# Nine normalizations of a two-block model: scale and shift folded into other operations, sums in another order

**Profiler page.** The page is one execution under the profiler, slowest core; times in us unless marked ns, Lnnn a source line. Parts: engine busy times, 40 slices in busy tenths (PEclk is TensorE's granted clock), DMA queues, the critical chain, the costliest instruction groups (busy, mean ns, idle before and its releaser), DMA issues.

```text
span 2516.0 us, 35860 instructions
## 1 busy us (share of the span) xinstructions
PE 2411.1 (96%) x13436; PEld 1926.3 (77%) x13436; DVE 1370.4 (54%) x2000; ACT 1007.1 (40%) x1539; POOL 250.5 (10%) x200
## 2 busy tenths in 40 slices
PE   8999998999999999898999998999999999999998
PEld 6776777888887776777888886777788888788886
DVE  4547666656545447756666544774443446534443
ACT  5535434323235535524323234574332233422333
POOL 0041211000012022302000004011000001000001
PEclk9999898999999999898999997999999999999998
DMA  4210013555422210002555521222222222222222
GB/s 156 82 59 18 19 36 120 196 185 196 148 102 76 82 67 34 18 11 94 197 185 192 177 100 67 68 100 77 93 100 92 96 96 76 72 95 92 100 92 83
DMA packets 68796, 248.33 MB, mean 99 GB/s; under 512 B 7632, under 2 KB 8144, under 8 KB 68688
## 3 DMA queue, kind: packets, MB, share of 16 engines
q1 hardware_dynamic: 68688, 246.85, 28.3%
HBM read 244.72 MB, written 2.10 MB: 98 GB/s over the span
## 4 chain that ended last, share of the span: by engine, by line
PE 85%; DVE 7%; ACT 4%; issue 3%; POOL 1%; DMA 0%; SPq 0%; DVEq 0%; ACTq 0%; POOLq 0%
PE dense L580 24%; PE dense L581 23%; PE dense L582 23%; PE aux L678 2%; PE aux L829 1%; ACT wh L1287 1%; PE aux L800 1%; PE aux L993 1%; PE aux L685 1%; PE aux L907 1%; PE aux L918 1%; DVE wl L1903 1%; PE aux L964 1%; PE aux L816 1%; PE aux L580 1%
## 5 line engine op out<-in xcount | busy, mean ns | idle before, releaser
L580 PE MATMUL dense<-xh,wh 128*128 128x512 f32 x1840 | 733.2, 399 | 25.0 <-DVE wl L1903 10.3
L1287 ACT ACTIVATE wh<-raw 128x1024 fp32r<-128x1024 f32 x346 | 366.7, 1060 | 972.0 <-PE dense L582 964.3
L1903 DVE TENSOR_TENSOR wl<-raw,wh 128x1024 fp32r<-128x1024 f32 x346 | 428.5, 1239 | 550.0 <-ACT wh L1287 548.5
L582 PE MATMUL dense<-xh,wl 128*128 128x512 f32 x1840 | 718.1, 390 | 0.0
L581 PE MATMUL dense<-xl,wh 128*128 128x512 f32 x1840 | 718.0, 390 | 0.0
L580 PEld LDWEIGHTS dense<-xh,wh 128*128 128x128 f32 x1840 | 346.3, 188 | 123.6 <-issue 29.1
L581 PEld LDWEIGHTS dense<-xl,wh 128*128 128x128 f32 x1840 | 346.4, 188 | 73.2 <-issue 4.3
L582 PEld LDWEIGHTS dense<-xh,wl 128*128 128x128 f32 x1840 | 346.1, 188 | 73.5
L580 PE MATMUL dense<-hidh,wh 128*128 128x512 f32 x928 | 368.6, 397 | 4.5 <-DVE hidl L1935 1.9
L581 PE MATMUL dense<-hidl,wh 128*128 128x512 f32 x928 | 367.7, 396 | 0.0
L582 PE MATMUL dense<-hidh,wl 128*128 128x512 f32 x928 | 367.6, 396 | 0.0
(11 more groups left out here) (371 smaller groups left out, 2515.2 us busy)
## 6 DMA issues: line engine op xcount, KB each, us to landing
raw<-stream SPq DMA_DIRECT2D x362, 512.0 KB, 3.4
mraw<-mod_stream SPq DMA_DIRECT2D x96, 512.0 KB, 3.8
x<-x_t SPq DMA_DIRECT2D x4, 512.0 KB, 6.7
y_t<-x SPq DMA_DIRECT2D x8, 256.0 KB, 2.1
cst<-consts SPq DMA_DIRECT2D x1, 993.0 KB, 9.3
band<-bands SPq DMA_DIRECT2D x1, 576.0 KB, 4.3
cond<-c_rows SPq DMA_DIRECT2D x1, 512.0 KB, 10.2
pv_next<-vecs SPq DMA_DIRECT2D x3, 82.5 KB, 4.3
```

The costliest lines, as they stand in the source:

```text
L580: pe.matmul(o, a, h, start=first, stop=False)
L582: return pe.matmul(o, b, h, start=False, stop=last)
L1287: act.activation(wh[:, slot].rearrange("p k m -> p (k m)"), raw[:, slot, :], ACT.Copy).then_inc(hi_done, 1)
L1903: tt(wl[:, slot].rearrange("p k m -> p (k m)"), raw[:, slot, :], wh[:, slot].rearrange("p k m -> p (k m)").bitcast(F32), SUB)\
```

**Old kernel.**

| what | value |
|---|---|
| median of 3 runs | 2514.47 us (2512.3 to 2515.47) |
| the profiled execution | 2517.81 us |
| its span, first to last instruction | 2516.0 us |
| busy: TensorE, its weight loads, DVE, ACT, POOL | 96%, 77%, 54%, 40%, 10% |
| granted clock of TensorE, mean | 0.97 |
| chain that ended last: PE, DVE, ACT, issue, POOL | 85%, 7%, 4%, 3%, 1% |

**Task.**

```python
def layer_norm(x, g, b):
    mu = jnp.mean(xf, axis=-1, keepdims=True)
    var = jnp.mean(jnp.square(xf - mu), axis=-1, keepdims=True)
    return ((xf - mu) * lax.rsqrt(var + LN_EPS) * g + b).astype(x.dtype)

def rms_norm_2(x, g):
    y = xf * lax.rsqrt(jnp.mean(xf * xf, axis=-1, keepdims=True) + EPS)
    return (y * g.astype(jnp.float32)).astype(x.dtype)

def modulate(h, shift, scale):
    return h * (1.0 + scale[:, None, :]) + shift[:, None, :]

# first block, each of 2 layers
x = layer_norm(DEEPNORM_ALPHA * x + mix, ln1_g, ln1_b)                # norms 0, 2
x = layer_norm(DEEPNORM_ALPHA * x + hid @ ffn_w_down, ln2_g, ln2_b)   # norms 1, 3
# second block, layers 0 and 1
h = modulate(rms_norm_2(x, norm_mix_g[i]), sh_m, sc_m)                # norms 4, 6
h = modulate(rms_norm_2(x, norm_ffn_g[i]), sh_f, sc_f)                # norms 5, 7
return rms_norm_2(x, final_norm_g)                                    # norm 8
```

**Change tried.** It does six things. (1) `normal` becomes one DVE operation that multiplies by the row and by the scale vector (`gain`). (2) Shift and rounding become one ACT operation from `nt` into `xh`; `xl` is taken by DVE from `nt`, the shift vector and `xh`. For a layer norm ACT still writes `x` itself, after `xh`. (3) `paired` takes the tiles of norms 0 to 2 in their natural order. POOL's `xl` of tiles 1, 3 and 5 waits for `x` (`n_aff`) in place of `xh`. (4) The sums of norms 0 and 2 are taken in another order, and the last weight preparation of the projection moves behind the last square. (5) The sums of norm 4 go to TensorE tile by tile, without POOL, in another PSUM bank. (6) Small operations on the modulation vectors (`folds`, seven DVE operations, one ACT) move from behind norm 3's tiles to ahead of its statistics; the last two additions of the second block's first projection go ahead of a weight preparation; norm 8 is one DVE operation for each tile, in place.

```diff
-LN_ORDER = (0, 2, 1, 4, 3, 6, 5, 7)
...
+                if k == 4:
+                    for m in range(KT):
+                        pe.wait_ge(sq_ready, 8 * k + m + 1)
+                        add(1, sq[:, m % 2, :], m == 0, m == KT - 1, aux[3])\
+                            .then_inc(sums_tile if m < KT - 1 else sums_pe, 1)
...
+                if k in (0, 2):
+                    pe.wait_ge(n_mul, 8 * k)
+                    pe.wait_ge(bank_free[1], tail)
+                    add(0, x[:, KT - 1, :], True, False)
+                    pe.wait_ge(sums_tile, 7 * k + 9)
+                    add(0, norm_sum[:], False, True)
+                    pe.wait_ge(sq_added, 3 * k + 6)
+                    add(1, norm_sq[:], False, False)
+                    pe.wait_ge(sq_ready, 8 * k + 8)
+                    add(1, sq[:, 1, :], False, True).then_inc(sums_pe, 1)
...
-            def layer_norm(k, g, b, then=None):
+            def layer_norm(k, b, then=None):
...
                     act.wait_ge(n_mul, 8 * k + m + 1)
+                    if then is None:
+                        act.activation(xh[:, m, :], nt[:, m % 2, :], ACT.Identity,
+                                       bias=vec(b, m)).then_inc(xh_ready, 1)
                     act.activation(x[:, m, :], nt[:, m % 2, :], ACT.Identity,
-                                   scale=vec(g, m), bias=vec(b, m)).then_inc(n_aff, 1)
-                    act.wait_ge(n_aff, 8 * k + m + 1)
-                    if then is None:
-                        split_hi(xh[:, m, :], x[:, m, :])
-                    else:
+                                   bias=vec(b, m)).then_inc(n_aff, 1)
+                    if then is not None:
+                        act.wait_ge(n_aff, 8 * k + m + 1)
                         square(then, m)
...
-                        if e:
+                        if e and a < 3:
                             done(pl, C_WO + 4 + a)
                         act.wait_ge(bank_free[e], pl.bank(C_WO + 5 + a, e))
                         square(L * 2, 2 * a + e)
+                done(pl, C_WO + 7)
...
-            def modulated(k, scale, bias):
-                act.wait_ge(fold_ready, 1)
+            def modulated(k, bias):
                 norm_stats(k)
...
-                    act.activation(nt[:, m % 2, :], nt[:, m % 2, :], ACT.Identity,
-                                   scale=scale(m), bias=bias(m)).then_inc(n_aff, 1)
-                    act.wait_ge(n_aff, n0 + m + 1)
-                    split_hi(xh[:, m, :], nt[:, m % 2, :])
+                    act.activation(xh[:, m, :], nt[:, m % 2, :], ACT.Identity,
+                                   bias=bias(m)).then_inc(xh_ready, 1)
...
-                else:
+                elif i < 3:
                     done(pl, s, i)
+                else:
+                    done(pl, s, i, False)
                 act.activation(nt[:, j, :], dbank[j][:], ACT.Identity, scale=scale(m),
                                bias=bias(m)).then_inc(bank_free[j], 1)
+                if i == 3:
+                    prepare(pl, s + 2, i)
...
-            def normal(m):
-                tt(nt[:, m % 2, :], x[:, m, :], aux[4][:], MUL).then_inc(n_mul, 1)
+            def normal(m, gain):
+                stt(nt[:, m % 2, :], x[:, m, :], gain, aux[4][:], MUL, MUL).then_inc(n_mul, 1)
+            def shifted_low(m, shift):
+                stt(xl[:, m, :], nt[:, m % 2, :], shift, xh[:, m, :].bitcast(F32), ADD, SUB)\
+                    .then_inc(xl_ready, 1)
...
                     if m >= 2:
                         dve.wait_ge(n_aff, 8 * k + m - 1)
-                    normal(m)
+                        if xh_at is not None:
+                            dve.wait_ge(xl_ready, xl_at + m - 1
+                                        - sum(1 for t in POOL_LOW if t < m - 1))
+                    normal(m, vec(g, m))
...
             for m in range(KT):
-                if m >= 2:
-                    dve.wait_ge(out_tile, m - 1)
-                normal(m)
+                stt(x[:, m, :], x[:, m, :], vec2("final_g", m), aux[4][:], MUL, MUL)\
+                    .then_inc(out_tile, 1)
...
                 for m in POOL_LOW:
-                    pool.wait_ge(xh_ready, xh_at + m + 1)
+                    pool.wait_ge(n_aff, x_at + m + 1)
```

More of the change, by code:

```diff
@@ L674, in section, with add @@
                             dense(pl, s + j, i, h, l, tiles)
-            def add(n, src, first, last):
+            def add(n, src, first, last, bank=aux[4]):
                 for t in range(BLOCKS):
-                    m = pe.matmul(aux[4][:, 4 * n + t:4 * n + t + 1],
+                    m = pe.matmul(bank[:, 4 * n + t:4 * n + t + 1],
                                   src[:, t * P:(t + 1) * P], const("ones", n=1),
@@ L694, in norm_sums @@
                 centred = tail is not None
+                if k == 4:
[4 more added lines that the diff above has]
+                    pe.wait_ge(n_mul, 8 * k)
+                    pe.wait_ge(stat_ready, k + 1)
+                    rows(aux[4], 2).then_inc(rows_pe, 1)
+                    for _ in range(spare):
+                        pe.matmul(aux[0][:], const("ident"), cst[:, 0:S], start=True, stop=True)
+                    return
+                if k in (0, 2):
+                    pe.wait_ge(n_mul, 8 * k)
+                    pe.wait_ge(bank_free[1], tail)
[6 more added lines that the diff above has]
+                    add(1, sq[:, 1, :], False, True).then_inc(sums_pe, 1)
+                    pe.wait_ge(mean_ready, k + 1)
+                    rows(aux[5], 0).then_inc(mean_pe, 1)
+                    pe.wait_ge(stat_ready, k + 1)
+                    rows(aux[4], 2).then_inc(rows_pe, 1)
+                    for _ in range(spare):
+                        pe.matmul(aux[0][:], const("ident"), cst[:, 0:S], start=True, stop=True)
+                    return
                 parts = ((0, norm_sum[:], x[:, KT - 1, :]),
@@ L1095, in _ @@
                 else:
-                    paired(pl, C_MLA, L * 2, shared_low(13, 3), LN_ORDER)
+                    paired(pl, C_MLA, L * 2, shared_low(13, 3), range(KT))
                 latent_sums(L)
@@ L1133, in _ @@
                         arriving(pl, up, L * 2 + 1, 2 * tiles,
[L1134 removed]
+                                 shared_low(8 + L * 10, L * 6), range(KT))
                     else:
@@ L1885, in _ @@
             norm_stats(8)
-            for m in range(KT):
-                act.wait_ge(n_mul, 8 * norms_scaled(8) + m + 1)
-                act.activation(x[:, m, :], nt[:, m % 2, :], ACT.Copy,
-                               scale=vec2("final_g", m)).then_inc(out_tile, 1)
         @block.vector
@@ L1984, in centred_tiles, with norm_tiles @@
                         dve.wait_ge(xh_ready, xh_at + m + 1)
-                        low(xl[:, m, :], x[:, m, :], xh[:, m, :], xl_ready)
-            def norm_tiles(k, xh_at, xl_at):
+                        shifted_low(m, vec(b, m))
+            def norm_tiles(k, gain, shift, xh_at, xl_at):
                 dve.wait_ge(rows_pe, norms_scaled(k) + 1)
-                normal(0)
+                normal(0, gain(0))
                 for m in range(KT):
@@ L1994, in norm_tiles @@
                             dve.wait_ge(xl_ready, xl_at + m)
-                        normal(m + 1)
+                        normal(m + 1, gain(m + 1))
                     dve.wait_ge(xh_ready, xh_at + m + 1)
-                    low(xl[:, m, :], nt[:, m % 2, :], xh[:, m, :], xl_ready)
+                    shifted_low(m, shift(m))
             for m in range(KT):
@@ L2331, in residual, with folds, fold, gain @@
                         .then_inc(bank_free[s % 2], 1)
+            def folds():
+                dve.wait_ge(mod_out, DEPTH)
+                def fold(dst, l, at, gain):
+                    return stt(small[:, dst, :], mod[:, l, at:at + 8], 1.0, gain, ADD, MUL)
+                def gain(name, l):
+                    return pv2[:, V2[name] + 8 * l:V2[name] + 8 * l + 8]
+                fold(4, 0, 8, gain("mix_g", 0))
+                fold(5, 0, 32, gain("ffn_g", 0))
+                fold(9, 1, 8, gain("mix_g", 1))
+                fold(10, 1, 32, gain("ffn_g", 1))
+                dve.wait_ge(shift_hi, 1)
+                tt(shift_l[:], mod[:, 1, 0:8], shift_h[:].bitcast(F32), SUB).then_inc(shift_ready, 1)
+                tt(small[:, 8, :], mod[:, 0, 16:24], gain("b_out", 0), MUL)
+                tt(small[:, 11, :], mod[:, 1, 16:24], gain("pool_scale", 0), MUL)\
+                    .then_inc(fold_ready, 1)
             for L in range(DEPTH):
@@ L2770, in _ @@
             gated_inputs()
-            for k, ready, value in ((5, xc_ready, 8), (6, n_aff, 48), (8, n_aff, 56)):
+            for k, ready, value in ((5, xc_ready, 8), (6, xl_ready, XL2 + 16), (8, xl_ready, XL2 + 32)):
                 clear_sums(k, ready, value)
```

62 lines of the change are left out of this document (25 added, 37 removed).

**Predicted.** Dense matmuls on TensorE (85% of the chain) bound the kernel; only TensorE's waits or other work can give time. Gains 9.8 + 4.7 + 0.6 + 2.0 + 2.1 + 0.9 = 20.1 us led to 2494.5, range 2488 to 2505.

**After the run.** Run time went down by 0.74%.

The changed kernel takes 2495.07 us (median of 4 runs, 2491.82 to 2499.29) against 2513.86 (2512.3 to 2515.47) of the kernel before: a ratio of 0.9926, with an interval of 0.9907 to 0.9946. On another occasion, with more runs (experiment 12), it was 0.9919 (0.9907 to 0.9932). The forecast was 2494.5. The profiled execution took 2497.81, with a span of 2496.0; the span forecast was 2495.9.

What follows compares the result with a forecast made beforehand.

Steps and rivals of the forecast that it cites:

- Part 1: Sums of norms 0 and 2: inputs early, four sums without a gap; gain 4.9 us each, 9.8 in both.
- Part 2: Tiles of norms 0, 1 and 2: first pairs end sooner by fused operations and natural order; gain 4.7 us.
- The walk through the eight tiles: First pair of norm 0: TensorE's tile starts followed from 2.8 to 14.2 us after `normal`, end at 15.5.
- rival (a): Tiles 1, 3 and 5: POOL's operation takes 1.82, costing 4.8 us, tile gain gone: 2499; chance 0.10.
- The order gives more: First pairs of norms 0 to 2: fused operations gain only 0.2 us on the first tile; natural order gives more.
- Part 3: Norm 3 into norm 4: sums on TensorE instead of POOL, first two or three at full clock; gain 0.6 us.
- Part 4: Tiles of norms 4, 5 and 7: first `xl` earlier; gain 0.5 us in norm 4, 0.75 in the others, 2.0 together.
- Part 5: Norm 5: weight preparation behind the operand gains 0.85 us, square root's table load ahead of the variance 1.3; together 2.1.
- Part 6: The end: ACT's eight output operations go and DVE writes the output; gain 0.9 us, 0.5 if output DMAs limit.
- (b): Low clock takes the sums: norms 0 and 2 gain only 2.7 us each, norm 4 loses 0.6: 2500; chance 0.11.
- (c): Gain absorbed because next chunk's weights are late after each pair: under 9 us left, 2506 to 2514; chance 0.04.
- (d): Slower: clock falls at short waits, stays low through first pairs of norms 0 to 2, 26 us: 2520; chance 0.03.

Runs made afterwards that it cites:

- experiment 12: The changed kernel unaltered, run once more: ratio 0.9919 (0.9907 to 0.9932) to the kernel before.
- experiments 3 and 4: Changed kernel with, singly, old order of norms 0 and 2's sums (ratio 0.9925), or weight preparation back ahead of the last square (0.9914).
- experiment 1: Changed kernel with the tiles of norms 0 to 2 in the old order 0, 2, 1, 4, 3, 6, 5, 7, fused operations kept: ratio 0.9914.
- experiment 11: Changed kernel without the spare matmuls behind the rows of all norms: ratio 0.9927, median 2495.79 us.
- experiment 2: Kernel before with only the tiles of norms 0 to 2 put in natural order: ratio 0.9992 (0.9978 to 1.0006).
- experiment 5: Changed kernel with old order of norms 0 and 2's sums and weight preparation ahead of the last square: ratio 0.9946, median 2502.27 us.

**Why the prediction was right, point by point.**

**Part 1, 9.8 forecast, 8.8 in the first trace, 9.0 on average.** The step was right: inputs early, four sums without a gap, started 0.87 after the dense matmuls (0.8 forecast). The bounds, 2.7 to 6.0 a norm by the clock alone, held all that was seen: 10.4 less 4.6 is 5.8, 10.1 less 6.6 is 3.5. Undone singly, the order costs 3.1 for both norms and the preparation 2.0 at most (experiments 3 and 4), together 9.0: only both hold the first `add` until 3.39, and then all four `add`s run at half.

**Part 2, 4.7 forecast, 4.8 measured.** The walk through the eight tiles was right: starts of 2.71, 4.78 and 7.97 for tiles 0, 1 and 3 against 2.8, 4.9 and 8.1, end 15.4 against 15.5. POOL took 1.29 to 1.30 on each of its tiles in norms 0 to 2, so rival (a) fell. Its one conflict came where it was put: the low part of tile 6, begun 0.42 before POOL's tile 5 was done (403.58 and 1.30), took 0.97 in place of 0.74 and ended 11.65 after `normal` (11.9 forecast). That DVE was held there agrees with the port rule cited from the Trainium skill, SBUF — State Buffer, section "Who interferes with whom". The step that failed is "The order gives more": order and fused operations gave 0.6 to 0.9 each. The prediction compared the end with both against the old end, and never walked the old order with the new operations. That norm 1's half-clock matmuls came from the long wait is not borne out (experiment 1); why the clock fell there in one trace stays open. The 0.5 lost in norm 1's rows is the clock's too: in experiment 12 they took 3.54.

**Part 3, 0.6 forecast, 0.9 measured.** Two `add`s at full and the rest at about half, as put; TensorE became the bound of the sums, as put (ACT waits 0.46 for it).

**Part 4, 2.0 forecast, 2.7 measured.** The step that failed is that the spare matmuls bind norm 4's start. They ended 2.4 after `normal` in place of 3.4 (2.65 long in place of 3.62), and experiment 11 shows that the first tile binds: without them the pair starts at the same 2.34. Norm 4 so gained 0.9 in place of 0.5. "DVE's pace stays" held but for its size: one low part every 1.44 to 1.46, about 0.02 less than the 1.47 of the forecast. Over seven tiles that is the 0.15 by which norms 5 and 7 gained more than 0.75.

**Part 5, 2.1 forecast, 1.5 in the trace.** Both mechanisms are confirmed at their size, 1.34 for the load and 0.92 for the preparation. The difference is the clock in the last sum, which the prediction named as its lower bound.

**Part 6, 0.9 forecast, 1.3 measured**, of which 0.3 is the clock in the sum of norm 8 (experiment 2, without this part, has the same 2.64) and 1.0 the output.

Parts 4 and 6, 3.7 of the 20, were not undone by themselves: they rest on the two traces laid side by side, and on experiment 11 for the start of the pair. The forecast's lower bound of 7.6 counts part 6 at 0.9; with the 0.5 that the prediction gives it at least, it is 7.2.

**Rivals.** (b) was right in kind: with 4.61 where all sums ran at full clock and some 0.8 for each at half, 6.09 and 5.60 mean three of the eight at half, where the prediction put two to three; (b) itself wanted all of them. (c) fell as a main story, with the reserve of experiment 5. (d) fell: in the changed kernel's two traces no first pair of norms 0 to 2 took over 15.41. What was not foreseen is that code which the change leaves alone moves by 2 to 6 us from one execution to the next. That it came to nothing on balance here is luck, and the closeness of 2495.07 to 2494.5 is partly that.

**What to carry to other kernels.**

Where two engines feed a third in turn, list when each piece is ready and run the consumer over that list, once for each order and each set of operations; that gave the ends to 0.1 us, while the split of a gain was wrong where one of the four cases was not run. An instruction that loads a function table should carry a single wait: a second one, though long met, can put the first on the load. Compare stretches at equal clock before a difference of 1 us is put down to an edit.

**What the runs showed of the hardware.**

Two executions of one kernel differed by 10.7 us in span at mean granted clocks of 0.973 and 0.980; TensorE was busy 2412.2 and 2397.9, and DVE, ACT and POOL as long in both, to 0.4. After the dense matmuls ahead of norm 0, the same sums ran with four, or with two, of four `add`s at full clock (statistics at 4.61 and 6.09). Matmuls of 128x512 behind each `add`, one or two, did not keep the clock up in norm 4: after three `add`s of 0.95 to 1.06 the later ones took 1.70. One load of a function table of 1.28 waited for the variance when its square root had two waits, and ran ahead of it when it had one (1.54 and 0.20 from the statistics to the square root).
